# A hybrid attention and mixture-of-experts layer: the routing at the end of the tail stage put in another order

**Profiler page.** One profiled execution on the slowest core, in us unless ns is written; L12 is line 12 of the kernel. 1 busy time (PEld: TensorE's weight loads), 2 busy tenths in 40 slices (PEclk: granted clock), 3 DMA queues, 4 the chain that ended last, 5 costly groups with the idle time before them and its releaser, 6 DMA issues. The chain is left out here.

```text
span 1547.3 us, 23608 instructions
## 1 busy us (share of the span) xinstructions
PE 1425.1 (92%) x9109; PEld 1191.5 (77%) x9109; DVE 846.3 (55%) x1050; ACT 696.7 (45%) x951; POOL 167.0 (11%) x127
## 2 busy tenths in 40 slices
PE   5999999999999997888899999899848989999984
PEld 4789899999999895555667699787737867888862
DVE  6421001112323306999776645543358988999956
ACT  7421011112222215777677711221217776777743
POOL 0000000000000001000000012211112323243310
PEclk9999999999999999999999999999969999999997
DMA  9364343437656525334443044454456998999566
GB/s 339 101 180 130 97 116 102 115 102 191 202 174 193 174 91 176 103 103 137 137 124 110 2 147 139 162 185 157 173 174 214 289 337 281 274 282 280 121 162 246
DMA packets 234512, 263.87 MB, mean 171 GB/s; under 512 B 93017, under 2 KB 186341, under 8 KB 234393
## 3 DMA queue, kind: packets, MB, share of 16 engines
q1 hardware_dynamic: 224896, 227.75, 46.5%
q0 software_dynamic: 9504, 34.61, 9.2%
HBM read 241.61 MB, written 74.18 MB: 204 GB/s over the span
## 5 line engine op out<-in xcount | busy, mean ns | idle before, releaser
L739 PE MATMUL G<-hhi,proj_whi 128*128 128x384 f32 x768 | 177.8, 339 | 0.0
L739 PE MATMUL G<-hhi,proj_wlo 128*128 128x384 f32 x768 | 175.5, 336 | 0.0
L739 PE MATMUL G<-hlo,proj_whi 128*128 128x384 f32 x768 | 175.5, 336 | 0.0
L815 DVE TENSOR_TENSOR proj_wlo<-proj_wraw,proj_whi 128x1024 fp32r<-128x1024 f32 x32 | 39.1, 1221 | 233.3 <-ACT proj_whi L761 233.3
L2216 DVE TENSOR_TENSOR experts_ulo<-plain,experts_uhi 128x2048 fp32r<-128x2048 f32 (+1 forms) x68 | 151.2, 2226 | 19.1 <-ACT experts_uhi L2150 16.8
L739 PEld LDWEIGHTS G<-hhi,proj_whi 128*128 128x128 f32 x768 | 135.7, 188 | 2.4 <-DVE proj_wlo L815 1.9
L739 PEld LDWEIGHTS G<-hlo,proj_whi 128*128 128x128 f32 x768 | 137.4, 188 | 0.0
L739 PEld LDWEIGHTS G<-hhi,proj_wlo 128*128 128x128 f32 x768 | 137.4, 188 | 0.0
L2150 ACT ACTIVATE experts_uhi<-plain 128x2048 fp32r (+1 forms) x68 | 126.4, 1864 | 20.5 <-PEq L78 10.4
L2076 PE MATMUL G<-experts_uhi,experts_ghi 128*128 128x512 f32 x264 | 108.9, 412 | 8.3 <-DVE experts_glo L2221 6.5
L1167 ACT ACTIVATE items_WT<-TB 128x512 f32<-128x512 f32 (+1 forms) x168 | 86.3, 554 | 53.5 <-PE TB L1094 52.3
(11 more groups left out here) (346 smaller groups left out, 2650.2 us busy)
## 6 DMA issues: line engine op xcount, KB each, us to landing
plain<-in_w_dram SPq DMA_DIRECT2D x132, 512.0 KB
plain<-in_w_dram SPq DMA_DIRECT2D x33, 1024.0 KB
proj_wraw<-in_w_ada_dram SPq DMA_DIRECT2D x24, 512.0 KB
proj_wraw<-in_w_in_dram SPq DMA_DIRECT2D x20, 512.0 KB
gate_d<-proj_full SPq DMA_DIRECT2D x15, 576.0 KB, 2.8
pre_raw<-in_w_ada_dram SPq DMA_DIRECT2D x32, 256.0 KB, 6.5
out_dram<-proj_tok SPq DMA_DIRECT2D x32, 256.0 KB, 4.5
proj_wraw<-in_w_gate_dram SPq DMA_DIRECT2D x16, 512.0 KB
```

Source lines behind the costliest of these rows:

```text
L739: m = pe.matmul(G[:, g + c, 0:CH], w[r][:, k, :], a[:, k, c * CH:(c + 1) * CH], start=k == 0 and q == 0, stop=k == KD - 1 and q == 2)
L815: dve.tensor_tensor(lo, src, hi.bitcast(F32), ALU.subtract).then_inc(w_lo, 1)
```

**Starting point.**

| | us |
|---|---|
| median of 3 runs | 1552.0 (1551.7 to 1553.55) |
| the profiled execution | 1549.04 |
| its span in the trace | 1547.3 |
| PE busy | 1425.1 (92% of the span) |
| DVE busy | 846.3 (55%) |
| ACT busy | 696.7 (45%) |
| POOL busy | 167.0 (11%) |

**Reference program.**

```python
h = rmsnorm(x, g_mix) * (1.0 + scale1) + shift1
proj = h @ w_in
...
ya = sweep_queries(lambda qp, qq: sb_attend(qp, qq, k_sb, v_sb, k_pos), q_pos, qa)      # 8 stick-breaking heads
yb = sweep_queries(lambda qp, qq, ff: fox_attend(qp, qq, ff, ...), q_pos, qb, f_q)      # 8 forgetting heads
...
x = x + gate1 * ((ga * ua + gb * ub) @ w_out)
h2 = rmsnorm(x, g_moe) * (1.0 + scale2) + shift2
x = x + gate2 * hier_moe(h2, w_rg, b_rg, w_re, b_re, w1, w3, w2)
```

**Modification.** In the items stage `high_y` and `low_y` of the stick-breaking steps come as soon as those of the fox steps: one iteration after the step on ACT, two on DVE. In the tail:

- the last tile's residual, squares, scaling and shift are done in halves of 512 columns, and PE may transpose the first half before the second is ready; ACT's `take(6)` stands ahead of the last tile's squares;
- DVE computes the slots right after the ends, then `to`, then `at` in two halves, and only then the table of experts; `tile_side` and `tiles_known` come after the token numbers;
- the three products with the weights move from DVE to POOL;
- PE's counting starts with the first half of `at`, and 24 matmuls on the identity are put ahead of it;
- ACT copies the gate row ahead of its one-hot product.

The experts stage starts with 6 matmuls on the identity instead of 12.

```diff
@@ items, ACT
-                        if 0 <= i - 3 < N_SB and y_last(i - 3):
-                            high_y(i - 3)
...
-                        if fox(i - 1) and i <= NS and y_last(i - 1):
+                        if 0 <= i - 1 < NS and y_last(i - 1):
                             high_y(i - 1)
@@ items, DVE
-                        if fox(i - 2) and i - 2 < NS and y_last(i - 2):
+                        if 0 <= i - 2 < NS and y_last(i - 2):
                             low_y(i - 2)
...
-                        if 0 <= i - 3 < N_SB and y_last(i - 3):
-                            low_y(i - 3)
@@ tail, POOL
+                    pool.wait_ge(tile_onehot, 1)
+                    pool.wait_ge(w_split, 1)
+                    for c in range(3):
+                        pool.tensor_tensor(to[:, :, 3 + c, :], to[:, :, 0, :], wp[:, c, :].unsqueeze(2).to_broadcast(m18), ALU.mult).then_inc(w_onehot, 1)
@@ tail, PE
+                            if i == TT:
+                                pe.wait_ge(onehot, 2)
...
+                    for _ in range(24):
+                        pe.matmul(G[:, 5, 0:P], ident[:], ident[:], start=True, stop=True)
                     pe.wait_ge(onehot, 1)
@@ tail, ACT
+                    def last_root():
+                        t = TT - 1
+                        act.wait_ge(half_ready, 1)
+                        act.activation(h2[t % 2][:, 0:512], x1[t % 3][:, 0:512], ACT.Square, accum_out=ss_half[:]).then_inc(half_squared, 1)
+                        act.wait_ge(half_squared, 1)
+                        act.activation(ss_half[:], ss_half[:], ACT.Identity, bias=eps[:, 0:1], scale=1.0 / D).then_inc(half_root, 1)
+                        act.wait_ge(x1_ready, t + 1)
+                        act.activation(h2[t % 2][:, 512:D], x1[t % 3][:, 512:D], ACT.Square, accum_out=ss[:, t:t + 1]).then_inc(squared, 1)
+                        act.wait_ge(squared, t + 1)
+                        act.wait_ge(half_root, 1)
+                        act.activation(ss[:, t:t + 1], ss[:, t:t + 1], ACT.Sqrt, bias=ss_half[:], scale=1.0 / D).then_inc(rooted, 1)
...
+                        if t == TT - 1:
+                            take(t - 2)
+                            last_root()
@@ tail, DVE
+                    def last_residual():
+                        t = TT - 1
+                        h, x = h2[t % 2], x1[t % 3]
...
+                        dve.wait_ge(h2_out[t % 2], 16 * (t // 2))
+                        dve.wait_ge(h2_turned, t - 1)
...
+                        for c, done, mult, ready in ((0, half_done, 1, half_ready), (1, prod_done, 2, x1_ready)):
+                            cs = slice(c * 512, (c + 1) * 512)
+                            dve.wait_ge(done, 1 if c == 0 else t + 1)
+                            dve.tensor_tensor(h[:, cs], G[:, 2 * (t % 2) + c, :], rows_of[2][1][:, cs], ALU.mult).then_inc(gated, 1)
+                            dve.wait_ge(gated, t + mult)
+                            dve.tensor_tensor(x[:, cs], x[:, cs], h[:, cs], ALU.add).then_inc(ready, 1)
...
+                    dve.wait_ge(tile_onehot, 1)
+                    do(dve.tensor_tensor(to[:, :, 1, :], to[:, :, 0, :], tile_id[:].unsqueeze(2).to_broadcast(m18), ALU.mult))
+                    for h in range(2):
+                        hs = slice(h * TT, (h + 1) * TT)
+                        dve.tensor_tensor(at[:, hs], cols[:].unsqueeze(1).to_broadcast([P, TT, P]), sl_b[:, hs].unsqueeze(2).to_broadcast([P, TT, P]),
+                                          ALU.is_equal).then_inc(onehot, 1)
                     m15 = [P, SLOT_TILES, NE - 1]
                     do(dve.tensor_tensor(cmp[:], ends[:, 0:NE - 1].unsqueeze(1).to_broadcast(m15), jl[:].unsqueeze(2).to_broadcast(m15), ALU.is_le))
                     do(dve.tensor_reduce(te[:], cmp[:], AX, ALU.add))
                     do(dve.tensor_copy(tile_expert[:], te[:]))
+
+                    dve.wait_ge(counted, 1)
+                    col = lambda bank, c: TB[:, bank, c * SLOT_TILES:(c + 1) * SLOT_TILES]
+                    do(dve.tensor_copy(te2[:], col(0, 2)))
+                    dve.scalar_tensor_tensor(token, col(0, 1), float(P), te2[:], ALU.mult, ALU.add).then_inc(token_ready, 1)
                     do(dve.tensor_tensor(cmp[:, 1:SLOT_TILES, 0], te[:, 1:SLOT_TILES], te[:, 0:SLOT_TILES - 1], ALU.not_equal))
...
+                    dve.tensor_scalar(tile_side[:, 1:SLOT_TILES], tile_side[:, 1:SLOT_TILES], 1, None, ALU.bitwise_and).then_inc(tiles_known, 1)
                     dve.wait_ge(tiles_known, 1)
@@ experts, PE
-                    for _ in range(12):
+                    for _ in range(6):
                         pe.matmul(G[:, 5, 0:P], ident[:], ident[:], start=True, stop=True)
```

More of the change, by code:

```diff
@@ L1477, in stage_tail @@
                 ss = sb("ss", [P, TT])
+                ss_half = sb("ss_half", [P, 1])
                 wr = sb("wr", [P, KD, LO])
@@ L1657, in out @@
                                                   start=k == 0 and q == 0, stop=k == KD - 1 and q == 2)
+                            if t == TT - 1 and half == 0:
+                                m.then_inc(half_done, 1)
                         if halves[-1] == 1:
@@ L1661, in turn @@
                     def turn(t):
-                        pe.wait_ge(h2_ready, t + 1)
+                        if t < TT - 1:
+                            pe.wait_ge(h2_ready, t + 1)
+                        else:
+                            pe.wait_ge(half_turn, 1)
                         if t:
@@ L1665, in turn @@
                         for k in range(KD):
+                            if t == TT - 1 and k == 4:
+                                pe.wait_ge(h2_ready, TT)
                             m = pe.transpose(G[:, 4 + k // 4, (k % 4) * P:(k % 4 + 1) * P], h2[t % 2][:, k * P:(k + 1) * P], ident[:])
@@ L1764, in _ @@
                     for t in range(TT + 3):
-                        if t < TT:
+                        if t == TT - 1:
+                            take(t - 2)
+                            last_root()
+                        elif t < TT:
                             root(t)
-                        if 2 <= t < TT + 1:
+                        if 2 <= t < TT + 1 and t != TT - 1:
                             take(t - 2)
@@ L1775, in _ @@
                         act.activation(v, v, ACT.Exp).then_inc(s_out, 1)
+                    act.wait_ge(gate_done, 1)
+                    for j in range(4):
+                        act.activation(gate_row[LO * j:LO * j + NR, 0:256], gate_strip(j), ACT.Copy).then_inc(gate_taken, 1)
                     act.wait_ge(consts, 13)
@@ L1778, in _ @@
                     act.activation(to[:, :, 2, :], to[:, :, 0, :], ACT.Copy, scale=row_id[:, 0:1]).then_inc(row_onehot, 1)
-                    act.wait_ge(gate_done, 1)
-                    for j in range(4):
-                        act.activation(gate_row[LO * j:LO * j + NR, 0:256], gate_strip(j), ACT.Copy).then_inc(gate_taken, 1)
                 @block.vector
@@ L1819, in _ @@
                         low(c)
-                    for t in range(TT):
+                    for t in range(TT - 1):
                         residual(t)
                         norm(t)
+                    last_residual()
+                    last_norm()
                     step = Count(dve_step)
@@ L1878, in _ @@
                     do(dve.tensor_tensor_scan(ends[:], cnt[:], zero16[:], 0.0, ALU.add, ALU.add))
[L1879 to L1891 removed]
+                    do(dve.tensor_tensor(cnt[:], ends[:], cnt[:], ALU.subtract))
                     do(dve.tensor_tensor(DD[:], TB[:, 1, 0:TT * NE].rearrange("p (t e) -> p t e", e=NE), total[:].rearrange("p e t -> p t e"), ALU.add))
@@ L1915, in _ @@
+                    m15 = [P, SLOT_TILES, NE - 1]
+                    do(dve.tensor_tensor(cmp[:], ends[:, 0:NE - 1].unsqueeze(1).to_broadcast(m15), jl[:].unsqueeze(2).to_broadcast(m15), ALU.is_le))
+                    do(dve.tensor_reduce(te[:], cmp[:], AX, ALU.add))
+                    do(dve.tensor_copy(tile_expert[:], te[:]))
                     dve.wait_ge(counted, 1)
                     col = lambda bank, c: TB[:, bank, c * SLOT_TILES:(c + 1) * SLOT_TILES]
-                    step.inc(dve.tensor_copy(te[:], col(0, 2)))
@@ L1918, in _ @@
-                    do(dve.tensor_scalar(te2[:], col(0, 0), spare[:, 1:2], spare[:, 0:1], ALU.mult, ALU.add))
-                    dve.scalar_tensor_tensor(token, col(0, 1), float(P), te[:], ALU.mult, ALU.add).then_inc(token_ready, 1)
+                    do(dve.tensor_copy(te2[:], col(0, 2)))
+                    dve.scalar_tensor_tensor(token, col(0, 1), float(P), te2[:], ALU.mult, ALU.add).then_inc(token_ready, 1)
+                    do(dve.tensor_tensor(cmp[:, 1:SLOT_TILES, 0], te[:, 1:SLOT_TILES], te[:, 0:SLOT_TILES - 1], ALU.not_equal))
@@ new lines, in _ @@
+                    do(dve.tensor_tensor_scan(te[:, 1:SLOT_TILES], cmp[:, 1:SLOT_TILES, 0], zero16[:, 0:1].to_broadcast([P, SLOT_TILES - 1]), 0.0,
```

(6 more changed lines are left out.)

60 lines of the change are left out of this document (29 added, 31 removed).

**Estimate beforehand.** Bounds: DVE in stick-breaking, PE in fox, SP's wait for gate-row writes and POOL's last instruction in the tail. -4.1 + 8.4 - 2.7 + 0.3 = +1.9, taken as 2: median 1552.0 becomes 1554.0, range 1548.0 to 1558.5.

**Effect.** About level: a run takes 0.29% more time than it did.

| | us |
|---|---|
| before, median of 12 runs | 1551.31 (1549.37 to 1554.66) |
| changed, median of 12 runs | 1555.55 (1552.0 to 1558.17) |
| ratio | 1.0029, 95% interval 1.0022 to 1.0037 |
| profiled execution of the changed kernel | 1555.56, its span 1553.9 |

The change makes the kernel slower by 0.29%, about 4.5 us by the ratio. The forecast was 2 us, a median of 1554.0 in a range of 1548.0 to 1558.5, and as the likeliest outcome (0.51) a change of less than 0.2%. The median lies in the range, but the change is over 0.2%, the outcome that had 0.35. The profiled execution of before (1549.04) lies 2.3 us under its median, that of the changed kernel on its median.

A forecast was written before the change was run, and what follows sets the result against it.

The forecast's parts named there:

- Items: Items stage: sooner high_y and low_y save 3.6 us where fox begins and 0.5 between stick-breaking pairs, 4.1 in all.
- Rival 4: Items: fox's first low_y waits for high_y, the stall moves from PE to DVE, nothing saved there; 1557.6 us, chance 0.13.
- Last tile: Tail's last row tile: take(6) ahead of the squares saves 2.3 us; the halves bring little.
- the lower of the two cases of the step (1.1): Last row tile: if PE does not keep 2.4 GHz, 1.1 us are saved instead of 3.4.
- Table moved: Tail routing: eight table instructions leave the way of the slots, saving 2.7 us up to `to`.
- DVE and POOL: Tail, up to the token numbers: POOL's products block DVE's two-input operations, costing DVE up to 4.2 us.
- Rival 2: Tail: no block between DVE and POOL for these bf16 forms, 4.2 us less, 1549.8 us; chance 0.15.
- PE's 24 matmuls: Tail counting: they take 5.4 to 10.9 us, and the count at 1143.4 stays hidden under DVE's 1145.6.
- Rival 3: Tail: the 24 matmuls stay at 1.2 GHz and become the bound, +1.8 us or more, 1555.8 us; chance 0.13.
- Loads and writes: End of tail: later tiles_known delays SP's loads and the gate row's writes queued behind them; PE starts experts 8.4 us later.
- Rival 1: End of tail: gate row's writes do not wait for the loads, landing in 2.3 us; sum -4.8, 1547.2 us; chance 0.07.
- Experts: Start of experts: six matmuls fewer save 2.7 us; a longer low clock in mm_up costs 0.3 (bounds 0 and 1.5).

The follow-up runs named there:

- products_on_dve: Changed kernel with the three weight products on DVE instead of POOL, behind the places: 1553.53 us, ratio 1.0015 to before.
- no_24: Changed kernel without the 24 matmuls on the identity ahead of the counting: 1554.82 us, ratio 1.0018 to before.
- table_early: Changed kernel with the table of experts, sides and tiles_known computed ahead of the slots again: 1546.78 us, ratio 0.9974 to before.
- writes_first: Changed kernel with SP's gate row writes issued ahead of its wait for tiles_known and the weights' loads: 1546.81 us, ratio 0.9963 to before.
- combined_6: combined_12 with 6 instead of 12 matmuls on the identity ahead of the experts: 1545.40 us, ratio 0.9957 to before.
- combined_12: Changed kernel plus writes_first, products_on_dve and no_24, tiles_known given once the expert table is written, 12 matmuls ahead of the experts: 1543.33 us, ratio 0.9955 to before.
- items_only: Kernel before with only the sooner high_y and low_y of the stick-breaking steps: 1548.62 us, ratio 0.9980 to before.
- gather_first: combined_12 with tiles_known behind the token numbers and sides again, so loads follow POOL's gather: 1544.09 us, ratio 0.9947 to before.
- whole_tile: Changed kernel with the last row tile's halves undone, take(6) still ahead of its squares: 1552.73 us in one run.

**Why the prediction was right, and where its size was off.**

The direction and the mechanism of the tail were right, the size was not: about 2 us forecast, about 4.5 measured. The median of 1555.55 lies 1.6 us from the forecast 1554.0 also because the median of before came out at 1551.31 and not at the 1552.0 that the forecast started from. By its own steps:

- **Items, 4.1 us saved**: 3.7 in the trace, 3.1 alone by the times. At the boundary 3.5 of the 3.6 us came. Of the half us between stick-breaking pairs 0.16 showed (from the first scan to the scan of step 35 it was 153.09 us and is 152.93). Rival 4 fell: high_y came in time.
- **Last tile, 2.3**: 1.7. take(6) ahead of the squares ran at once, at 1109.91. The clock fell before turn(8) (1.93 us), so the lower of the two cases of the step (1.1) was the nearer one.
- **Table moved, 2.7**: 2.65 (14.71 to 12.06 us from L to `to`).
- **DVE and POOL, up to 4.2 lost**: 2.8. The row of 919.02 named the right thing, and products_on_dve shows it; the blocks don't come as a full turn each: two thirds of the upper bound that was taken. Rival 2 fell.
- **PE's 24 matmuls, hidden**: yes, to within 0.01 us (no_24). Rival 3 fell: the 24 took 5.62 us, near the 5.4 of the high clock. Without the block they are in the way all the same, by 0.9 us.
- **Loads and writes**: the step that decides. The load came 8.7 us later (9.6 forecast), load to landing took 13.0 instead of 11.9 us, as forecast, and PE started 7.5 us later (8.4 forecast). That the gather's share makes the 1.1 is not shown: in table_early, where the gather is issued 10.3 us behind the first load, it is 13.2. table_early and writes_first each take the whole loss away, so it is shown from both ends. Rival 1 fell. By its own sum it lay 6.7 us below the forecast (-4.8 against 1.9), not "some 5". And the 2 us that the prediction takes for it from the Trainium skill's page "DMA: Bandwidth & Descriptors" (Anatomy of one DMA) stand there for transfers that GpSimd issues, while these writes are SP's.
- **Experts, 2.7 saved and 0.3 lost**: this is the step that failed. The row of twelve matmuls in 5.44 us was read as removable time, and the longer low clock was put at 0.3 (bounds 0 and 1.5). 2.5 us were saved, but turn_rows(0) took 0.9 and mm_up of tile 1 took 1.4 us more at the low clock. Some 0.2 are left at tile 2, none at the end, instead of 2.4. The second pair, combined_6 and combined_12, also shows no gain.

The sum with the measured terms is -3.7 + 7.5 + 0 = 3.8, near the 4.5 of the ratio (3.4 to 5.7). Against the trace of before, that of the changed kernel has 1.4 us more in the experts and 0.5 us more in the tail's first eight tiles (114.17 against 113.70); in other traces of the same code the latter is 113.72 to 114.28. From PE's start to the end of the trace the experts take 391.5 to 395.4 us in the seven traces with six matmuls and 389.6 to 394.8 in the five with twelve. This I take for spread and not for the change.

The chance of slower by over 0.2% was put at 0.35, behind 0.51 for no change. It rested on the 2.4 us of the experts. Without them the forecast would have been 1556.4, on the slower side. So the step that failed is the main reason that the case that came true was ranked second.

**What to carry to other kernels.**

Before a table or a flag is moved behind other work, follow all that is queued behind the wait that it releases. A write of 36 KB that the stage's end waits for stood behind 3 MB of loads, and the late flag carried it along; in the changed kernel, moving that write ahead of the wait took some 10 us off. (In the kernel before, POOL ends 2.5 us behind the writes, so there the trace promises nothing from it; it was not run.) Short work on PE that only warms it up is not removable time until a trace shows that the next real matmuls keep the high clock. And order transfers by who waits for them, not by who is ready: with the gather 1 us ahead of the loads and not 0.4 us behind them the next stage started 2.4 us sooner. But follow such a gain to a later point before it is counted, since here it was gone two tiles on.

**What the runs showed of the hardware that was not expected.**

**POOL's last instruction follows its gather.** It takes 4.7 to 5.2 us in the ten traces where the gather of 128 rows is issued ahead of the loads or some 10 us behind them, and 8.2 and 7.6 us in the two where the loads were issued 0.4 us sooner (combined_12 and combined_6). In before, items_only, table_early and the two combined kernels it is what ends the tail; in gather_first it ends at 1146.1 and DVE at 1146.9.

**Traces differ by 4.5 us in a part of the experts that no edit touches.** Four tiles in a row, 11 to 14, each take new weights, and the DMA engines are full. In windows of 45 us around them, before and in combined_12 (PE, PEld, DVE, ACT and POOL busy, granted clock, DMA share, GB/s):

```profile
1254.10:1299.10 45.00, 38.43 (x168) 30.15 (x167) 35.20 (x29) 27.05 (x25) 14.68 (x8) 0.92 1.06 337
```

```profile
1251.85:1296.85 45.00, 40.60 (x184) 31.54 (x183) 38.19 (x33) 31.43 (x29) 15.86 (x8) 0.96 1.06 336
```

The rows of tile 32 are split 325.9 and 321.4 us behind PE's start, and 3.2 of these 4.5 us arise between tiles 10 and 14 (103.3 to 152.0 us, and 102.3 to 147.8). The trace of whole_tile shows 323.2, the other ten 325.5 to 327.1. The merge stage, which no edit touches either, has two lengths: 108.5 us in six of the twelve traces and 110.1 in the other six. Executions of one kernel spread over 3.5 to 11 us here, so single spans can't tell changes of 2 us apart. What sets a run's case stays open; as one trace of each kernel was kept, chance and a late effect of the edits are not told apart.
